# Decoder trunk on eight cores: the order of the work in the first tiles and of q's second rotation, and three choices of PSUM banks

## The chip, the cores and the metric

The kernel runs on the 8 cores of one Trainium2 chip. Each core takes one sequence of the batch of 8, and the cores exchange nothing. The metric is the device time of the slowest core in microseconds (us), the median of several executions. The profile shows one execution on the slowest core, here core 6.

## The reference

Two layers, each with two sub-layers, on x of (8, 2048, 1024) float32:

```python
for l in range(DEPTH):                       # DEPTH = 2
    h = rmsnorm(x, norm_mix_pre[l])
    q, k, v, g_ret, sc_b, sc_c, sc_x, cf_a, cf_b, gate_logits = split(h @ w_in[l])
    qh, kh = rotary(q), rotary(k) * 64 ** -0.5          # 4 heads of 64; v has 4 of 128
    o = head_groupnorm(retention_chunkwise(qh, kh, vh)) # chunks of 128 positions, state carried on
    y_ret = (silu(g_ret) * o) @ w_ret_out[l]
    y_sc = (sc_b * causal_dwconv(sc_c * sc_x, sc_conv_w[l])) @ w_sc_out[l]      # 3 taps
    c = causal_dwconv(cf_a * sigmoid(cf_b), cf_conv_w[l], cf_conv_b[l])         # 31 taps
    y_cf = silu(layernorm(c, cf_ln_g[l], cf_ln_b[l])) @ w_cf_out[l]
    merged = sum of sigmoid(gate_logits)[b] * y_b over the three branches
    x = x + rmsnorm(merged @ w_o[l], norm_mix_post[l])
    h = rmsnorm(x, norm_ffn_pre[l])
    gate, val = split(causal_dwconv(h @ w_up[l], ffn_conv_w[l]))                # 3 taps
    x = x + rmsnorm((silu(gate) * val) @ w_down[l], norm_ffn_post[l])
```

## The kernel before

A core works through four passes `s` = 0 to 3: pass `s` is layer `s % 2` of half `s // 2` of the sequence (1024 positions, 8 tiles of 128). x lies in `X` (8 tiles, float32), the normed and transposed activations in `HT` (bf16). Weights come in blocks, in the order in which they are used, through a ring of 32 KB in each partition; GpSimd (`pool_prog`) issues their loads (L1273), SyncE all others: x, the rope tables, the exchange of halves for the rotary embedding (`exchange`, L1388) and the shifted copies for the 31 taps (L1407).

Each engine has a program of its own, written out by hand in one order (`tensor_prog`, `scalar_prog`, `vector_prog`, `pool_prog`, `sync_prog`), and executes it strictly in that order. Semaphores join them. PSUM has 8 banks of 128x512 float32; `Banks.take` gives them out round robin on TensorE's side and tells which operation must have read a bank before it is written again, and TensorE waits for that one. During the retention part only banks 0 to 5 go round (`banks.size = 6`); banks 6 and 7 are kept for the outputs `o` of the tiles.

The parts of a pass that matter here, in TensorE's order:

- `transposes` (L380) of the tiles of h, evicted into `HT` by ScalarE (`evict`, L748). In pass 0 the tiles of x come by DMA: ScalarE squares each (`square_x`, L742), GpSimd takes the root (`root_x`), VectorE norms it (`pre`, L939).
- `qk` (L394): the projections of k and q, for positions 0 to 511 (`pt` 0) and 512 to 1023 (`pt` 1), 16 matmuls each, evicted by ScalarE (L771). SyncE then exchanges the halves, and VectorE rotates in three steps: `cosine` (L957), `sine` (L965), `rotated` (L973). `decay` (L981) makes q times its decay from it.
- `ret`: eight tiles `i`. Each has v and g (`ret_vg`, L409 and L415, 8 matmuls each), a transpose of k and the scores (`ret_scores`, L425 and L434), one `cf_front(s, j, pt)` (L551, 16 matmuls; ScalarE's tanh L814, VectorE's product L1105) or one `cf_conv` (L566, the 31 taps), the output and the state (`ret_out`, L454, L457, L465), and the transposes of the tile before (`ret_tail`, L475). Scores of tiles 4 to 7 need the second half of k and q rotated. VectorE has for a tile: `ret_front` (L993, L998), `ret_gate` of the tile before (L1051), the product of `cf_front`, `ret_stats` (L1007, L1011), `ret_state` (L1027 writes the state from PSUM, L1035 copies it), `ret_shift` (L1043), and between these the steps of the second rotations.
- `ln` (L580): means (`"m"`) and mean squares (`"e2"`) over the channels, 8 matmuls with a matrix of 1/512 each. Their sources are `CB` (L824) and `CSQ` (L826), which ScalarE evicts from the convolution, `cb` before `csq`; ScalarE ends the retention part with `ret_tail(s, 7)` (L794), and reads the means in L831 and L832.
- `sc`, `merge`, `wo`, `up` and `down`: the rest of the layer.

The second score bank of tile 4, `s1`, is in every pass one that was last given to tile 3's `kv`, so its next write waits for `ret_state(s, 3)`, by its semaphore `rs` (L1027). This is so before and after the change, and stands in this piece of `ret_scores`:

```python
for ab in range(2):
    b, free = banks.take(("s%d" % ab,) + k, ret_dve, k + ("sm%d" % ab,))
    pe.wait_ge(*free)
pe.wait_ge(qk_dve, (s, "rope", "q", i // 4))
```

## Time and profile before

| | us |
|---|---|
| median of 3 executions (lowest, highest) | 2250.89 (2249.1, 2252.64) |
| the profiled execution, its own time | 2249.81 |
| its span on core 6, the slowest | 2248.3 |
| spans of cores 0 to 5 | 2239.1, 2239.5, 2241.9, 2237.1, 2237.3, 2239.4 |
| span of core 7 | 2244.7 |
| granted TensorE clock, mean: core 6; the others | 0.988; 0.990 to 0.993 |
| busy, core 6: TensorE, VectorE, ScalarE, GpSimd | 2140.1, 1281.5, 858.0, 548.3 |

PE is TensorE, DVE VectorE, ACT ScalarE, POOL GpSimd, SP SyncE. Times in rows are us from the span's start. A row of the timeline gives start, length and count of a run of like instructions, and in brackets how long the engine sat idle before it and what released it. A granted clock of 1.00 is TensorE's 2.4 GHz, 0.50 is 1.2 GHz. A row of 16 matmuls of 512 columns takes 3.6 us at the first (with the last one's drain).

### The profile page before, as it was taken

Reading aid. Unit: us, or ns where it says so; the run is one execution under the profiler, and the core shown is the slowest. Engines: PE = TensorE matmul, PEld = TensorE weight load, DVE = VectorE, ACT = ScalarE, POOL = GpSimd, SP = SyncE. Lnnn points to the kernel's source line nnn. Section 1 sums busy time; section 2 is a strip of 40 time slices with the busy share of each in tenths; the row PEclk is TensorE's granted clock in tenths of the full one; section 3 lists DMA queues with packets and bytes.
Section 4 is the critical chain, followed back from the end, with each engine's and each line's share of the span. In section 5 each row is a group of like instructions: output and inputs, shape, how many; then the busy total and the mean of one; then the engine's idle time right before and its main releaser. Section 6 shows DMA issues by size and latency. Waiting matters only on the chain.

```text
span 2248.3 us, 32305 instructions; the slowest of 8 cores (2237.1 to 2248.3 us)
## 1 busy us (share of the span) xinstructions
PE 2140.1 (95%) x11144; PEld 999.3 (44%) x11352; DVE 1281.5 (57%) x1876; ACT 858.0 (38%) x1305; POOL 548.3 (24%) x649
## 2 busy tenths in 40 slices
PE   3899999999999999999989999999999999999998
PEld 2444444444444444444444444444444444444443
DVE  2755447773474445777347354677635734468752
ACT  3352226442335223544234422444324442254431
POOL 1111015442211102444211110344421110034420
PEclk9999999999999999999999999999999999999999
DMA  8644345871155443785335534287503354329511
GB/s 186 135 88 75 69 78 96 143 119 29 38 119 93 74 75 57 136 136 99 108 105 120 103 64 79 42 154 125 106 1 82 91 98 85 72 54 162 104 29 57
DMA packets 56720, 206.92 MB, mean 92 GB/s; under 512 B 9584, under 2 KB 9712, under 8 KB 50416
## 3 DMA queue, kind: packets, MB, share of 16 engines
q0 software_dynamic: 31680, 148.91, 38.9%
q1 hardware_dynamic: 24880, 55.92, 9.0%
q8 instruction: 94, 1.54, 0.3%
q14 instruction: 66, 0.54, 0.1%
HBM read 319.68 MB, written 8.39 MB: 146 GB/s over the span
## 4 chain that ended last, share of the span: by engine, by line
PE 85%; DVE 7%; issue 3%; DMA 2%; ACT 1%; POOL 0%; SPq 0%; DVEq 0%; ACTq 0%; POOLq 0%
PE PS L646 25%; PE PS L597 14%; PE PS L695 13%; PE PS L516 7%; PE PS L609 7%; PE PS L551 5%; PE PS L625 4%; PE PS L566 2%; PE PS L394 2%; DMA X<-x 2%; PE PS L409 2%; PE PS L415 2%; PE PS L380 1%; PE PS L528 1%; DVE arena L924 1%
## 5 line engine op out<-in xcount | busy, mean ns | idle before, releaser
L646 PE MATMUL PS<-HT,RING 128*128 128x512 bf16 x2760 | 608.1, 379 | 15.4 <-ACT HT L748 5.1
L646 PEld LDWEIGHTS PS<-HT,RING 128*128 128x128 bf16 x2816 | 274.4, 98 | 342.4 <-issue 14.8
L597 PE MATMUL PS<-HT,RING 128*128 128x512 bf16 x1504 | 359.9, 379 | 1.7
L864 ACT ACTIVATE arena<-PS,PVt 128x1024 f32<-128x1024 f32 x176 | 195.7, 1114 | 298.0 <-PE PS L646 298.0
L695 PE MATMUL PS<-arena 128*128 128x512 bf16 x1376 | 304.7, 379 | 2.3 <-POOL arena L1348 0.6
L1168 DVE SCALAR_TENSOR_TENSOR arena<-PS,PVt,arena 128x1023 f32<-128x1023 f32 x176 | 225.7, 1282 | 119.8 <-ACT FH L866 71.7
L1348 POOL TENSOR_TENSOR arena<-arena 128x1024 bf16<-128x1024 f32 x88 | 206.9, 2351 | 347.0 <-DVE arena L1171 171.5
L1132 DVE SCALAR_TENSOR_TENSOR arena<-arena,PS 128x512 f32<-128x512 f32 x192 | 132.0, 687 | 254.8 <-PE PS L609 237.8
L854 ACT ACTIVATE arena<-PS 128x512 f32<-128x512 f32 x192 | 113.7, 596 | 357.1 <-PE PS L597 349.1
L1171 DVE SCALAR_TENSOR_TENSOR arena<-PS,PVt,arena 128x1022 f32<-128x1022 f32 x176 | 225.4, 1281 | 18.4
L1273 POOL DMA_DIRECT2D RING<-wst x176 | 100.7, 576 | 543.4 <-PE PS L609 463.4
L597 PEld LDWEIGHTS PS<-HT,RING 128*128 128x128 bf16 x1536 | 150.3, 98 | 181.3
L695 PEld LDWEIGHTS PS<-arena 128*128 128x128 bf16 x1408 | 137.0, 98 | 163.4 <-issue 1.8
L924 DVE TENSOR_TENSOR arena<-PS,GPOST 128x1024 f32<-128x1024 f32 x64 | 78.2, 1221 | 208.5 <-ACT arena L730 208.5
L609 PE MATMUL PS<-arena,RING 128*128 128x512 bf16 x752 | 194.8, 379 | 2.1 <-DVE arena L1079 1.2
L730 ACT ACTIVATE arena<-PS 128x1024 bf16<-128x1024 f32 x64 | 65.5, 1023 | 284.1 <-PE PS L695 239.0
L516 PE MATMUL PS<-HT,RING 128*128 128x512 bf16 x752 | 166.9, 379 | 0.8
L551 PE MATMUL PS<-HT,RING 128*128 128x512 bf16 x506 | 127.2, 408 | 8.1 <-ACT arena L771 7.8
L1286 POOL TENSOR_SCALAR NRM<-NRM 128x1 f32<-128x1 f32 x128 | 48.2, 377 | 328.6 <-ACT arena L730 271.6
L939 DVE SCALAR_TENSOR_TENSOR arena<-X,NRM,GPRE 128x1024 bf16<-128x1024 f32 x64 | 82.0, 1282 | 59.9 <-POOL NRM L1288 58.7
L609 PEld LDWEIGHTS PS<-arena,RING 128*128 128x128 bf16 x768 | 74.6, 98 | 93.2 <-issue 4.5
L516 PEld LDWEIGHTS PS<-HT,RING 128*128 128x128 bf16 x768 | 75.2, 98 | 90.5
(101 smaller groups left out, 2093.4 us busy)
## 6 DMA issues: line engine op xcount, KB each, us to landing
RING<-wst POOLq DMA_DIRECT2D x112, 512.0 KB, 7.7
RING<-wst POOLq DMA_DIRECT2D x32, 1152.0 KB, 10.2
arena<-wst POOLq DMA_DIRECT2D x44, 512.0 KB, 9.6
arena<-arena SPq DMA_DIRECT2D x256, 65.8 KB, 2.6
RING<-wst POOLq DMA_DIRECT2D x16, 1024.0 KB, 9.1
RING<-wst POOLq DMA_DIRECT2D x16, 768.0 KB, 15.2
X<-x SPq DMA_DIRECT2D x16, 512.0 KB, 4.6
arena<-arena SPq DMA_DIRECT2D x64, 128.0 KB, 2.3
```

The lines of the kernel that those rows point to most:

```text
L516: t = pe.e.matmul(PS[:, b, :], lhsT=W[:, kc, c * 128:(c + 1) * 128], rhs=HT[:, kc, pt * 512:(pt + 1) * 512], start=kc == 0, stop=kc == 7)
L551: t = pe.e.matmul(PS[:, b, :], lhsT=W[:, kc, c * 128:(c + 1) * 128], rhs=HT[:, kc, pt * 512:(pt + 1) * 512], start=kc == 0, stop=kc == 7)
L597: t = pe.e.matmul(PS[:, b, :], lhsT=Wg[:, kc, br * 128:(br + 1) * 128], rhs=HT[:, kc, sl], start=kc == 0, stop=kc == 7)
L609: t = pe.e.matmul(PS[:, b, :], lhsT=Wb[:, k4, br * 128:(br + 1) * 128], rhs=AB[br][:, k4, sl], start=k4 == 0, stop=k4 == 3)
L646: u = pe.e.matmul(PS[:, at[gv] + pt, :], lhsT=W[:, kc, gv * 128:(gv + 1) * 128], rhs=HT[:, kc, pt * 512:(pt + 1) * 512], start=kc == 0, st ...
L695: y = pe.e.matmul(PS[:, b + h, :], lhsT=ACTT[:, kc, t * 128:(t + 1) * 128], rhs=WD[:, kc, h * 512:(h + 1) * 512], start=kc == 0, stop=kc = ...
L854: act.e.activation(out=SGM[br], in_=bank(("mg",) + key), func=AF.Tanh, scale=0.5).then_inc(mrg_act.h, mrg_act.inc(key))
L864: a = act.e.activation(out=ACC[j % 2][gv], in_=pair(("up",) + key), func=AF.Copy, scale=PV[:, l, c:c + 1])
L1132: dve.e.scalar_tensor_tensor(out=out, in0=SGM[br], scalar=1.0, in1=bank(("my",) + key), op0=ALU.add, op1=ALU.mult).then_inc(mrg_dve.h, mrg ...
L1168: dve.e.scalar_tensor_tensor(out=acc[:, 1:1024], in0=u[:, 0:1023], scalar=PV[:, l, c + 1:c + 2], in1=acc[:, 1:1024], op0=ALU.mult, op1=ALU ...
L1171: v = dve.e.scalar_tensor_tensor(out=acc[:, 2:1024], in0=u[:, 0:1022], scalar=PV[:, l, c:c + 1], in1=acc[:, 2:1024], op0=ALU.mult, op1=ALU ...
L1348: pool.e.tensor_tensor(out=ACTT[:, j, :], in0=ACC[j % 2][1], in1=ACC[j % 2][0], op=ALU.mult).then_inc(up_pool.h, up_pool.inc((s, j)))
```

## The change

- VectorE: at tile 3, sine and rotation of q's second half stand ahead of `cf_front(2, 1)` and the tile's statistics; before, they stood behind them. At tile 0 `cf_front(1, 0)` moves behind `ret_front(0)` and the decay.
- TensorE: at tile 0, `cf_front(1, 0)` moves from before the scores to behind k's second projection. In pass 0 `cf_front(0, 1)` moves ahead of v and g. k's second projection takes banks 6 and 7; so do the layer norm's means, which now wait for `cb` in place of `csq`.
- ScalarE: in pass 0 the squares of x tiles 4 to 7 stand between the evictions; the eviction of tile 3, of k's and q's first half and of `cf_front(0, 0)` no longer stand behind the square of tile 7. At tile 0 the tanh of `cf_front(1, 0)` follows the eviction of k's second half.
- GpSimd: in pass 0 the fifth and sixth weight block (g and cf1) are issued after the roots of tiles 5 and 6, not 4 and 5.

```diff
--- before.py
+++ after.py
@@ -386,7 +386,7 @@
                 block_ready(s, which)
                 ht_ready(s, "m", pt * 4 + 3)
                 key = (s, which, pt)
-                b, free = banks.take(("qk",) + key, qk_act, key, 2)
+                b, free = banks.take(("qk",) + key, qk_act, key, 2, at=6 if (which, pt) == ("k", 1) else None)
                 for f in free:
                     pe.wait_ge(*f)
                 for c in range(2):
@@ -479,15 +479,18 @@
             def ret(s):
 
 
+
                 banks.size = 6
                 for i in range(8):
+                    if i == 0 and s == 0:
+                        cf_front(s, 0, 1)
                     ret_vg(s, i)
-                    if i == 0:
+                    if i == 0 and s > 0:
                         cf_front(s, 0, 1)
-                        cf_front(s, 1, 0)
                     ret_scores(s, i)
                     if i == 0:
                         qk(s, "k", 1)
+                        cf_front(s, 1, 0)
                     elif i == 1:
                         qk(s, "q", 1)
                     if 1 <= i <= 5:
@@ -571,11 +574,14 @@
 
                 for what, src in (("m", CB), ("e2", CSQ)):
                     key = (s, what)
-                    b, free = banks.take(("ln",) + key, ln_act if what == "m" else ln_dve, (s, "msq") if what == "m" else (s, "var"), 2)
+                    if what == "m":
+                        b, free = banks.take(("ln",) + key, ln_act, (s, "msq"), 2, at=6)
+                    else:
+                        b, free = banks.take(("ln",) + key, ln_dve, (s, "var"), 2)
                     for f in free:
                         pe.wait_ge(*f)
                     for pt in range(2):
-                        pe.wait_ge(cf_act, (s, 3, pt, "csq"))
+                        pe.wait_ge(cf_act, (s, 3, pt, "cb" if what == "m" else "csq"))
                         for j in range(4):
                             t = pe.e.matmul(PS[:, b + pt, :], lhsT=ONEC[:], rhs=src[j][:, pt * 512:(pt + 1) * 512], start=j == 0, stop=j == 3)
                     t.then_inc(ln_mm.h, ln_mm.inc(key))
@@ -868,25 +874,39 @@
                     act.wait_ge(up_dve, (s, j, 0))
                     act.e.activation(out=ACC[j % 2][0], in_=ACC[j % 2][0], func=AF.Silu).then_inc(up_act.h, up_act.inc((s, j, "s")))
 
-            for t in range(8):
+
+            for t in range(4):
                 square_x((0, "m", t))
-                if 1 <= t <= 4:
+                if t >= 1:
                     evict((0, "m", t - 1))
+            evict((0, "m", 3))
             for s in range(NS):
+                if s == 0:
+                    square_x((0, "m", 4))
                 qk(s, "k", 0)
                 if s == 0:
-                    evict((s, "m", 4))
+                    square_x((0, "m", 5))
+                    evict((0, "m", 4))
                 qk(s, "q", 0)
-                evict((s, "m", 6 if s > 0 else 5))
-                cf_front(s, 0, 0)
-                for t in range(7 if s > 0 else 6, 8):
-                    evict((s, "m", t))
+                if s == 0:
+                    square_x((0, "m", 6))
+                    evict((0, "m", 5))
+                    cf_front(s, 0, 0)
+                    square_x((0, "m", 7))
+                    for t in range(6, 8):
+                        evict((0, "m", t))
+                    cf_front(s, 0, 1)
+                else:
+                    evict((s, "m", 6))
+                    cf_front(s, 0, 0)
+                    evict((s, "m", 7))
                 for i in range(8):
                     ret_front(s, i)
                     if i == 0:
-                        cf_front(s, 0, 1)
+                        if s > 0:
+                            cf_front(s, 0, 1)
+                        qk(s, "k", 1)
                         cf_front(s, 1, 0)
-                        qk(s, "k", 1)
                     else:
                         ret_norm(s, i - 1)
                     if i == 1:
@@ -1201,13 +1221,17 @@
                 for i in range(8):
                     if i == 0:
                         cf_front(s, 0, 1)
-                        cf_front(s, 1, 0)
                     ret_front(s, i)
                     if i % 4 == 0:
                         decay(s, i // 4)
                     if i >= 1:
                         ret_gate(s, i - 1)
-                    if 1 <= i <= 5:
+                    if i == 3:
+                        sine(s, "q", 1)
+                        rotated(s, "q", 1)
+                    if i == 0:
+                        cf_front(s, 1, 0)
+                    elif i <= 5:
                         cf_front(s, (i + 2) // 2, i % 2)
                     ret_stats(s, i)
                     ret_state(s, i)
@@ -1218,9 +1242,6 @@
                     elif i == 2:
                         rotated(s, "k", 1)
                         cosine(s, "q", 1)
-                    elif i == 3:
-                        sine(s, "q", 1)
-                        rotated(s, "q", 1)
                     elif i == 4:
                         cf_taps(s, 0, 0)
                     elif i == 5:
@@ -1311,7 +1332,7 @@
             pool.wait_ge(ret_pool, "half")
             for t in range(8):
                 root_x((0, "m", t))
-                if t < 6:
+                if t < 4 or t in (5, 6):
                     load_after(-1, 1)
             load_after(-1)
             for s in range(NS):
```

How rows move, in the programs' own order. VectorE, tiles 3 and 4 of a pass (L1051 or L1071 is tile 2's gate, L1105 or L1125 the product of `cf_front(2, 1)`, L965 and L973 sine and rotation, now L985 and L993), before:

```order
L1051 TENSOR_TENSOR arena<-arena 128x512
L1105 SCALAR_TENSOR_TENSOR arena<-arena,PS 128x512
L1109 COPY GH<-arena 128x30
L1007 BN_STATS SMALL<-PS 128x6 x4
L1011 BN_AGGR SMALL<-SMALL 128x2 x4
L1027 SCALAR_TENSOR_TENSOR RS<-RS,CST,PS 64x128 x4
L1035 CAST RB<-RS 64x2x128 x2
L1043 SCALAR_TENSOR_TENSOR SMALL<-SMALL 128x4
L965 TENSOR_TENSOR arena<-arena 128x1024
L973 TENSOR_TENSOR arena<-arena 128x2x512
L993 TENSOR_TENSOR arena<-PS,CST 128x256
```

and with the change:

```order
L1071 TENSOR_TENSOR arena<-arena 128x512
L985 TENSOR_TENSOR arena<-arena 128x1024
L993 TENSOR_TENSOR arena<-arena 128x2x512
L1125 SCALAR_TENSOR_TENSOR arena<-arena,PS 128x512
L1129 COPY GH<-arena 128x30
L1027 BN_STATS SMALL<-PS 128x6 x4
L1031 BN_AGGR SMALL<-SMALL 128x2 x4
L1047 SCALAR_TENSOR_TENSOR RS<-RS,CST,PS 64x128 x4
L1055 CAST RB<-RS 64x2x128 x2
L1063 SCALAR_TENSOR_TENSOR SMALL<-SMALL 128x4
L1013 TENSOR_TENSOR arena<-PS,CST 128x256
```

The two steps of the rotation moved from behind the tile's small operations to ahead of its product, statistics and state.

TensorE, pass 0, tile 0 (L409 and L415 are v and g, L551 or L554 `cf_front`, L425 and L434 the scores, L394 the projection of k, L457 the tile's output), before:

```order
L409 MATMUL PS<-RING,HT 128x512 x8
L415 MATMUL PS<-RING,HT 128x512 x8
L551 MATMUL PS<-HT,RING 128x512 x32
L425 MATMUL PS<-IDB,arena 128x128 x2
L434 MATMUL PS<-arena 128x128 x4
L394 MATMUL PS<-HT,RING 128x512 x16
L457 MATMUL PS<-arena 128x128 x4
```

and with the change:

```order
L554 MATMUL PS<-HT,RING 128x512 x16
L409 MATMUL PS<-RING,HT 128x512 x8
L415 MATMUL PS<-RING,HT 128x512 x8
L425 MATMUL PS<-IDB,arena 128x128 x2
L434 MATMUL PS<-arena 128x128 x4
L394 MATMUL PS<-HT,RING 128x512 x16
L554 MATMUL PS<-HT,RING 128x512 x16
L457 MATMUL PS<-arena 128x128 x4
```

Of the two `cf_front` of tile 0, one now stands ahead of v and g (in pass 0 alone; in the others it stays behind them) and one between k's projection and the output.

## Rows read from the trace of the kernel before

**Rows 1.** Page: the chain that ended last, by engine.

```profile
PE 85%; DVE 7%; issue 3%; DMA 2%; ACT 1%; POOL 0%; SPq 0%; DVEq 0%; ACTq 0%; POOLq 0%
```

**Rows 2.** Waits of PE: total us, times, longest.

```profile
PE PS L434 <- DVE arena L973: 14.4, 4, 3.9
...
PE PS L580 <- ACT arena L794: 6.1, 2, 3.2
...
PE PS L580 <- ACT arena L826: 2.5, 2, 1.3
```

**Rows 3.** Timeline of PE, pass 1, tiles 3 and 4.

```profile
650.46 0.27 PE L425 MATMUL PS<-IDB,arena 128*128 128x128 bf16 x2
654.24 0.40 PE L434 MATMUL PS<-arena 64*128 64x128 bf16 x4 [3.50 <-DVE arena L973]
654.56 6.23 PE L551 MATMUL PS<-HT,RING 128*128 128x512 bf16 x16
660.63 0.27 PE L454 MATMUL PS<-RB,arena 128*128 128x256 bf16 x1
```

**Rows 4.** Windows of 1 us: busy by engine, granted clock, DMA share, GB/s.

```profile
653.00:654.00 1.00, 0.00 (x0) 0.00 (x0) 1.00 (x1) 0.23 (x1) 0.00 (x0) 0.52 0.75 156
659.00:660.00 1.00, 1.00 (x5) 0.32 (x3) 0.00 (x0) 0.00 (x0) 0.00 (x0) 0.57 0.23 53
```

**Rows 5.** Timeline of DVE, pass 1, tiles 3 and 4.

```profile
645.80 0.68 DVE L1051 TENSOR_TENSOR arena<-arena 128x512 bf16<-128x512 f32 x1
647.15 0.69 DVE L1105 SCALAR_TENSOR_TENSOR arena<-arena,PS 128x512 bf16<-128x512 f32 x1 [0.67 <-ACT arena L814]
...
649.33 1.40 DVE L1027 SCALAR_TENSOR_TENSOR RS<-RS,CST,PS 64x128 f32<-64x128 f32 x4
...
651.55 1.22 DVE L965 TENSOR_TENSOR arena<-arena 128x1024 f32<-128x1024 f32 x1
652.87 1.22 DVE L973 TENSOR_TENSOR arena<-arena 128x1024 bf16<-128x1024 f32 x1
...
655.41 1.21 DVE L981 TENSOR_TENSOR arena<-arena,CST 128x1024 bf16<-128x1024 bf16 x1
```

**Rows 6.** Timeline of PE, layer norm of pass 1: cores 1 and 7.

```profile
693.28 3.61 PE L580 MATMUL PS<-arena,ONEC 128*128 128x512 bf16 x16 [2.86 <-ACT arena L794]
...
696.69 5.19 PE L580 MATMUL PS<-arena,ONEC 128*128 128x512 bf16 x16 [2.87 <-ACT arena L794]
```

**Rows 7.** Timelines of PE, PE, DVE and ACT, core 6, tiles 0 and 1.

```profile
614.16 3.61 PE L394 MATMUL PS<-HT,RING 128*128 128x512 bf16 x16 [1.46 <-DVE arena L1105]
...
1169.67 3.61 PE L394 MATMUL PS<-HT,RING 128*128 128x512 bf16 x16 [1.74 <-DVE arena L1105]
...
1164.40 1.23 DVE L973 TENSOR_TENSOR arena<-arena 128x1024 bf16<-128x1024 f32 x1
...
621.76 0.60 ACT L780 ACTIVATE arena<-PS 128x512 bf16<-128x512 f32 x1 [1.13 <-PE PS L415]
```

**Rows 8.** Timelines of PE and ACT, layer norm of pass 1.

```profile
697.86 4.87 PE L580 MATMUL PS<-arena,ONEC 128*128 128x512 bf16 x15 [3.24 <-ACT arena L794]
...
695.42 0.75 ACT L824 ACTIVATE arena<-PS,PVt 128x512 bf16<-128x512 f32 x1
```

**Rows 9.** Timelines of ACT, DVE and PE, pass 0, the last tile of x.

```profile
48.25 1.06 ACT L742 ACTIVATE arena<-X 128x1024 bf16<-128x1024 f32 x1 [6.58 <-DMA X<-x]
...
55.29 1.94 ACT L748 ACTIVATE HT<-PS 128x1024 bf16<-128x1024 bf16 x2 [0.56 <-PE PS L380]
...
50.67 1.28 DVE L939 SCALAR_TENSOR_TENSOR arena<-X,NRM,GPRE 128x1024 bf16<-128x1024 f32 x1 [6.43 <-POOL NRM L1288]
...
50.46 3.57 PE L551 MATMUL PS<-HT,RING 128*128 128x512 bf16 x8 [7.81 <-ACT arena L771]
...
71.33 0.39 PE L457 MATMUL PS<-arena 128*128 128x128 bf16 x4
```

**Rows 10.** Page: DMA issues, KB each, median us from issue to landing.

```profile
RING<-wst POOLq DMA_DIRECT2D x16, 1024.0 KB, 9.1
...
arena<-arena SPq DMA_DIRECT2D x64, 128.0 KB, 2.3
```

## The prediction

> **What bounds the kernel now.** I read the chain of waits first: 85% of it is PE [rows 1], and the engine is busy for 2140 of 2248 us. So a time counts only if PE stands still for it, or runs its matmuls slower. Then I read PE's waits by what ended them [rows 2]. Four waits of 14.4 us in all, one in each pass, stand before tile 4's scores and end with the rotation of q's second half; four of 8.6 us in all stand before the layer norm's means and end with ScalarE's last evictions. Then I looked at the timeline around each, and at the granted clock by windows.
>
> The clock makes these waits dearer than they look. In pass 1 PE ends tile 4's transposes at 650.7 and stands 3.50 us; the 16 matmuls behind take 6.23 us [rows 3], where the same number takes 3.61 elsewhere [rows 7]. The windows show the granted clock at 1.2 GHz from about 653 to 659 [rows 4]: it falls while PE is idle and comes back some 5 us after PE has resumed. A wait of 3.5 us thus costs 3.5 + 2.6 = 6.1 us.
>
> **The change, part by part.** One execution is the base: 2249.81 us by its own time, 1.1 below the median of the runs.
>
> *1. q's second rotation at tile 3.* Nothing is added; sine and rotation run from 651.55 to 652.87 + 1.22 = 654.1, 2.55 us in all [rows 5]. They now start when tile 2's gate ends, at 647.15 - 0.67 = 646.5 [rows 5], and end at 649.05, before PE has finished tile 4's transposes at 650.7. So the wait for the rotation goes. What is late next: everything that stood ahead of it on VectorE. The product moves from 647.15 to 649.05, by 1.9 (2.55 less the 0.67 us in which VectorE stood idle before), and so do statistics and state. The state's L1027 is the one that tile 4's second score bank waits for; it ended at 649.33 + 1.40 = 650.73 and will end at 652.6. PE therefore does not go on at 650.7 but at about 652.75, and its wait shrinks from 3.50 to 2.0 us, not to nothing: 1.5 us gained per pass. The decay, which tile 4's output needs, follows tile 4's products and ends near 655.2; PE needs it only after the 16 matmuls of `cf_front`, at 656.5, so it is hidden, as are ScalarE's norm and the gate of tile 3, which come 1.9 us later too. If that cover were gone, each us would cost one.
>
> Does the clock stay up in a wait of 2.0 us? The nearest rows on one side are 1.46 and 1.74 us, behind which 16 matmuls took 3.61 us [rows 7]; on the other side 2.86 us with 3.61 behind it on core 1, and 2.87 us with 5.19 on core 7 [rows 6]. So near 2.9 us it goes either way, at 1.7 it stays up. 2.0 is nearest to 1.74, and I take no fall: 6.23 - 3.61 = 2.6 us gained. The bounds are 0 and 2.6 for each pass. Per pass 1.5 + 2.6 = 4.1 us. Pass 2's wait was 3.9, the longest [rows 2], with 0.4 more to gain. Sum of 4 x 4.1 + 0.4: **16.8 us**.
>
> The Trainium skill says, under "TensorE: Matmul & The Clock Gate" in the part on the HAM clock gate, that the gate samples activity on a clock of its own that doesn't start anew with the kernel, so that the point of a change differs from run to run. The two cores with equal waits and unequal matmuls agree with that [rows 6]. It is a rule against this change, since a wait made shorter is then only made luckier; it stands as a rival below.
>
> *2. The layer norm's means.* Their wait in pass 1 is 3.24 us and ends with the last eviction of the retention part [rows 8], because their banks had held that tile's transposes. The 15 rows of 16 matmuls that show take 4.87 us, so this wait too lowered the clock. Now the banks are 6 and 7, free long before, and the sources are the `cb` halves, the later of which is written at 695.42 + 0.75 = 696.2 [rows 8]. Four matmuls of the first half run while it is awaited; then 4 + 8 matmuls at 0.216 us each (3.61 less one drain, over 16) take 2.6 us and end at 698.8. Before, the 16 ended at 697.86 + 4.87 - 0.2 = 702.5. Gain 3.7 us. Pass 2 had the other long wait (6.1 - 3.24 = 2.9 us) [rows 2]: about 0.3 less, 3.4. In passes 0 and 3 the wait was 1.2 to 1.3 us for the last `csq` [rows 2]; there only the order of the halves gains, about 0.6 and 0.5. Sum **8.2 us**. The mean's eviction is not in its way: ScalarE is free for it at 697.2.
>
> *3. k's second projection.* It waited 1.46 us (pass 1; pass 3 has the same) for the product of `cf_front(1, 0)` [rows 7]; in banks 6 and 7 and ahead of `cf_front(1, 0)` it waits for nothing. The output of tile 0 now waits for its eviction, 1.0 us of ScalarE, hidden behind the 16 matmuls of `cf_front(1, 0)`. But the round of the other banks shifts: in passes 1 to 3 q's second projection gets banks that v and g of tile 1 had, and g's eviction ends at 621.76 + 0.60 = 622.4 [rows 7], where the projection started at 621.9. That costs 0.45 us in each of three passes. In pass 2 the scores of tile 0 now come 3.5 us earlier than before and meet q's first rotation, done only at 1164.40 + 1.23 = 1165.6 [rows 7]: PE arrives at 1164.1 and waits 1.5 of the 1.74 us that it no longer waits later. Sum 2 x 1.46 + 0.2 - 3 x 0.45 = **1.8 us**.
>
> *4. Pass 0.* The last tile of x arrives at 48.15 and ScalarE squares it at 48.25 [rows 9]; roots and loads before it may move, this arrival does not, as it hangs on the transfers alone. Before, PE stood 7.81 us until ScalarE, held up behind the square of tile 7, evicted k's first half [rows 9]. Now that work is done long before. But what replaces it is a wait for tile 7 itself: norm from 50.67 to 51.95 [rows 9], transposes 1.0, eviction 0.97, and `HT` is complete at 54.1. PE has been idle from about 45, at the low clock. From there to tile 0's output lie 64 matmuls at 0.216 = 13.8 us, 0.5 for transposes and scores, and the low clock's surcharge, 2.6 as above: the output starts at 71.0, before at 71.33 [rows 9]. Gain **0.3 us**; bounds -1 and +2, since the surcharge was partly paid before this stretch in the kernel before. On cores that got x sooner, VectorE's rotations were the bound, and they gain more, but they are not the slowest core.
>
> The exchanges of k and q (transfers of 128 KB, 2.3 us to landing [rows 10]) are now issued while x still flows, behind it in the same queue of SyncE; I cost them nothing, since x was issued first. At worst two groups of them push tile 7 back: 4.6 us. Moving g's and cf1's issue I cost at nothing as well: g is first read by tile 0, more than 10 us after it will have landed.
>
> The sum: 16.8 + 8.2 + 1.8 + 0.3 = 27.1 us. 2249.81 - 27.1 = 2222.7, and 1.1 more for the median: **2224 us**. Faster and slower mean by over 0.2%, that is 4.5 us, about what a measurement of this kernel can tell from no change.
>
> **The rivals.**
>
> *A, the forecast*: 2224, chance 0.58. For it speaks that every term has a wait in the rows.
>
> *B, the clock falls in the new waits too.* By the skill's rule a 2.0 us wait can be caught. Then 2.6 us of each pass are not gained: 4 x 2.6 = 10.4, 2234 us in all. Rows of 2.86 against it once and 2.87 for it once; the rows at 1.74 against it. Chance 0.15.
>
> *C, x comes sooner.* g's 1024 KB takes 9.1 us to land where it runs alone [rows 10]; if half of that was taken from tiles 6 and 7 of x, its later issue brings tile 7 forward by 4.5 us: 2219 us. The Trainium skill, "DMA: Bandwidth & Descriptors", section "Issuing engines are not separate DMA queues", has transfers of all engines interleave on the same DMA engines, which would give this. Against it: v stands before g in GpSimd's queue, and fills the same share until g's turn comes. Chance 0.07.
>
> *D, the rotation's wait is only exchanged.* If the state of tile 3 ends later than I work out (ScalarE's tanh or the norm hold it), PE still waits near 3.5 us and the clock falls: term 1 gives nothing, and 2241 us are left. Against it: L1027 has 1.5 us to spare by the rows. Chance 0.10.
>
> *E, slower: VectorE never works off the delay.* Its place is tiles 4 to 7 of every pass. VectorE comes 1.9 us later into tile 4; if a tile leaves it no slack, PE waits those 1.9 us at each of the four tiles for the score product or the bank: 4 x 4 x 1.9 = 30.4 us, 3 more than the whole gain, 2254 us. It decides from 1.7 us a tile. For it: VectorE was busy without a break through tiles 2 and 3 but for 0.67 us. Against it: tile 4 drops the two rotation steps, 2.55 us, that tile 3 took over. Chance 0.04.
>
> *F, other waits*, mostly the bank of g and of the decay, or gains of about 5 us less in all on the slowest core: 2229, chance 0.06.
>
> **How the numbers follow.** A, B, C and F lie within 2214 and 2238: A's own range is 2216 to 2230 (terms 2 and 4 and tile 7's arrival each move it by a few us), B's end 2238. D and E are left out, with some of the tails. Faster: A, B, C, D, F give 0.96; I keep 0.94. Same: 0.03, between D and E. Slower: 0.03.
>
> **What would show it.** Right: the four waits before L434 at about 2.0 us, ended by L1047 (the state, formerly L1027), and 16 matmuls of 3.6 us behind them; the means' waits below 0.5 us in all passes; q's second projection waiting 0.4 us for ScalarE's g in passes 1 to 3; tile 0's output of pass 0 near 71. Wrong: granted clocks of 0.50 behind tile 4's scores (B), tile 7 of x squared well before 48 (C), waits near 3.5 us at L434 (D), new waits of VectorE's making in tiles 5 to 7 (E).

## The result

The changed kernel takes 2233.15 us (median of its runs; three lie within 2232.9 to 2233.4), the kernel before 2249.99 us beside it: a ratio of 0.9923, 95% interval 0.9904 to 0.9943. That is 17 us faster; 26 were forecast (2224), and 2233 lies in the range. A later run of both gave 0.9924 (0.9910 to 0.9937). The profiled run took 2233.37 us; core 6 is the slowest again, its span went from 2248.3 to 2231.8 us. In some executions the cores of one die have a much lower mean granted clock than the other die, as in the fourth of the changed kernel (2578 us); ratios, mean spans and counts over cores leave such dies out.

The chain that ended last, from the page of the changed kernel, answers to [rows 1]:

```profile
PE 83%; DVE 8%; issue 3%; DMA 3%; ACT 1%; POOL 0%; SPq 0%; DVEq 0%; ACTq 0%; POOLq 0%
```

PE is still the bound. Its waits on core 6 (total us, times, longest), which answer to [rows 2]:

```profile
PE PS L434 <- DVE RS L1047: 8.9, 4, 2.4
...
PE PS L652 <- DVE arena L1196: 4.2, 2, 2.1
...
PE PS L586 <- ACT arena L830: 1.9, 4, 0.5
PE PS L415 <- DVE arena L1125: 1.6, 1, 1.6
PE PS L394 <- ACT arena L786: 1.5, 3, 0.5
```

The four waits before tile 4's scores fell from 14.4 to 8.9 us and now end with the state of tile 3 (L1047) in place of the rotation. The waits before the means fell from 8.6 to 1.9 us. New are 1.55 us before tile 0's `g` (once, in pass 1), 0.5 us before q's second projection (three times) and 1.05 us before tile 0's scores in pass 2.

**Tile 4.** The timeline of PE, core 6, scores of tile 4 and the 16 matmuls behind them, in passes 0 to 3; it answers to [rows 3]:

```profile
106.87 0.29 PE L434 MATMUL PS<-arena 64*128 64x128 bf16 x4 [2.27 <-DVE RS L1047]
107.10 3.62 PE L554 MATMUL PS<-HT,RING 128*128 128x512 bf16 x16
...
648.91 0.29 PE L434 MATMUL PS<-arena 64*128 64x128 bf16 x4 [2.30 <-DVE RS L1047]
649.27 5.23 PE L554 MATMUL PS<-HT,RING 128*128 128x512 bf16 x16
...
1200.96 0.29 PE L434 MATMUL PS<-arena 64*128 64x128 bf16 x4 [2.36 <-DVE RS L1047]
1201.19 5.30 PE L554 MATMUL PS<-HT,RING 128*128 128x512 bf16 x16
...
1744.93 0.29 PE L434 MATMUL PS<-arena 64*128 64x128 bf16 x4 [2.00 <-DVE RS L1047]
1745.33 3.61 PE L554 MATMUL PS<-HT,RING 128*128 128x512 bf16 x16
```

The waits are 2.0 to 2.4 us, as worked out. But behind two of the four the matmuls take 5.2 to 5.3 us. The windows of PE in pass 1 (us, busy, granted clock, DMA share, GB/s) show why, as [rows 4] did: 1.2 GHz from 649 on, back at 2.4 GHz by 653.

```profile
648.00:649.00 1.00, 0.09 (x4) 1.00 0.41 101
649.00:650.00 1.00, 0.92 (x6) 0.58 0.51 118
650.00:651.00 1.00, 1.00 (x4) 0.50 0.52 124
...
653.00:654.00 1.00, 1.00 (x6) 1.00 0.50 120
```

VectorE at tile 3 of the same pass, against [rows 5]: sine and rotation now run at 642.27, the product, the statistics and the state behind them, and the state's last piece ends at 648.66, which releases the scores.

```profile
642.27 1.22 DVE L985 TENSOR_TENSOR arena<-arena 128x1024 f32<-128x1024 f32 x1
643.59 1.23 DVE L993 TENSOR_TENSOR arena<-arena 128x1024 bf16<-128x1024 f32 x1
644.73 0.68 DVE L1125 SCALAR_TENSOR_TENSOR arena<-arena,PS 128x512 bf16<-128x512 f32 x1
...
647.26 1.40 DVE L1047 SCALAR_TENSOR_TENSOR RS<-RS,CST,PS 64x128 f32<-64x128 f32 x4
```

**The means**, pass 1: PE, against [rows 8]. The wait is 0.54 us where it was 3.24.

```profile
688.88 3.91 PE L586 MATMUL PS<-arena,ONEC 128*128 128x512 bf16 x16 [0.54 <-ACT arena L830]
```

**The shifted banks.** PE in pass 1 (tile 0's `g`, q's second projection) and in pass 3 (tile 0's `v`), against [rows 7], VectorE's product that `g` waits for, and, last, tile 0's `v` in pass 1 of the kernel before:

```profile
600.39 1.89 PE L415 MATMUL PS<-RING,HT 128*128 128x512 bf16 x8 [1.55 <-DVE arena L1125]
...
617.80 3.61 PE L394 MATMUL PS<-HT,RING 128*128 128x512 bf16 x16 [0.51 <-ACT arena L786]
...
1694.76 1.89 PE L409 MATMUL PS<-RING,HT 128*128 128x512 bf16 x8 [0.39 <-ACT arena L820]
...
599.59 0.65 DVE L1125 SCALAR_TENSOR_TENSOR arena<-arena,PS 128x512 bf16<-128x512 f32 x1
...
601.84 1.89 PE L409 MATMUL PS<-RING,HT 128*128 128x512 bf16 x8 [0.39 <-ACT arena L814]
```

So the wait of 0.39 us before `v` is not new: it stood in pass 1 and stands in pass 3.

**Pass 0.** ScalarE's square of x's last tile, then PE, against [rows 9]. The tile comes at 49.20 (before 48.25), PE waits 5.74 and 1.37 us for it in place of 7.81 us for k's eviction, and tile 0's output starts at 71.26, before at 71.33.

```profile
49.20 1.06 ACT L748 ACTIVATE arena<-X 128x1024 bf16<-128x1024 f32 x1 [3.80 <-DMA X<-x]
...
53.05 1.01 PE L380 MATMUL PS<-IDB,arena 128*128 128x128 bf16 x8 [5.74 <-DVE arena L959]
55.44 5.19 PE L554 MATMUL PS<-HT,RING 128*128 128x512 bf16 x16 [1.37 <-ACT HT L754]
...
71.26 0.39 PE L457 MATMUL PS<-arena 128*128 128x128 bf16 x4
```

**Where the 16.5 us of core 6 came from.** I compared when the same matmuls start in the two timelines of PE; the growth of the lead from one to the next is what a stretch gave. Tile 4's wait with the matmuls behind it gave 4.0, 2.2, 2.7 and 4.0 us in the four passes, the means 0.5, 3.5, 3.0 and 0.2. The last column is the same in the mean of the eight cores.

| term | forecast | core 6 | mean of 8 cores |
|---|---|---|---|
| 1, rotation | 16.8 | 12.8 | 9.7 |
| 2, means | 8.2 | 7.3 | 6.4 |
| 3, k's second projection and the round of banks, with the start of the pass | 1.8 | -0.7 | 0.5 |
| 4, pass 0 | 0.3 | -0.1 | 0.4 |
| not foreseen: the feed-forward stages | 0 | -2.7 | -1.0 |
| sum | 27.1 | 16.5 | 16.0 |

The last line is two falls of the clock on core 6. In pass 1 PE's 32 matmuls at the start of the feed-forward stage take 8.75 us behind a wait of 1.26 us; in its other passes 7.07, and so they did in the kernel before. The next wait is 0.7 us shorter for it, so 1.0 us is lost:

```profile
904.44 8.75 PE L652 MATMUL PS<-HT,RING 128*128 128x512 bf16 x32 [1.26 <-ACT HT L754]
914.11 2.10 PE L652 MATMUL PS<-HT,RING 128*128 128x512 bf16 x9 [0.91 <-DVE arena L1191]
```

In pass 3 the clock stands at 1.2 GHz from 2008 to 2011 behind the next wait, 2.09 us, which the kernel before has too, on core 6 without a fall: 1.7 us lost. The same row of the changed kernel and of the kernel before, and the changed kernel's window (us, busy, granted clock, DMA share, GB/s):

```profile
2007.52 139.98 PE L652 MATMUL PS<-HT,RING 128*128 128x512 bf16 x640 [2.09 <-DVE arena L1196]
...
2025.65 138.29 PE L646 MATMUL PS<-HT,RING 128*128 128x512 bf16 x628 [2.09 <-DVE arena L1176]
...
2008.00:2011.00 3.00, 3.00 (x8) 0.50 1.01 156
```

Over all profiles it falls behind 55 of the 191 waits of 2.09 us at that place, in the kernel before on five of eight cores in pass 2, in the changed kernel on one core in pass 2 and three in pass 3. So that part of core 6's loss is luck and not the edit's.

Line 3 holds 1.0 us of core 6 that no bank explains, and that is not there in the mean of the cores. At the start of pass 2 PE waits 0.57 us longer for the norm of x's last tile (before 4.49 us, here 5.06), and the 8 matmuls of `v` behind it take 3.47 us, before 3.01:

```profile
1146.92 1.01 PE L380 MATMUL PS<-IDB,arena 128*128 128x128 bf16 x8 [5.06 <-DVE arena L959]
1147.73 3.47 PE L409 MATMUL PS<-RING,HT 128*128 128x512 bf16 x8
```

### The profile page after: what moved, and what is told of

Same layout as the page of the kernel before. It is cut to its first block, busy times and chain, and to the rows that moved or that the text cites. A ratio compares the mean times of both kernels' runs of the same rounds, so it can differ in the third digit from the quotient of the medians.

```text
span 2231.8 us, 32527 instructions; the slowest of 8 cores (2217.8 to 2231.8 us)
## 1 busy us (share of the span) xinstructions
PE 2146.4 (96%) x11352; PEld 996.7 (45%) x11352; DVE 1280.7 (57%) x1876; ACT 859.0 (38%) x1305; POOL 548.5 (25%) x649
## 4 chain that ended last, share of the span: by engine, by line
PE 83%; DVE 8%; issue 3%; DMA 3%; ACT 1%; POOL 0%; SPq 0%; DVEq 0%; ACTq 0%; POOLq 0%
PE PS L652 25%; PE PS L603 14%; PE PS L701 14%; PE PS L519 7%; PE PS L615 7%; PE PS L631 4%; PE PS L554 3%; DMA X<-x 2%; PE PS L394 2%; PE PS L415 1%; PE PS L409 1%; PE PS L569 1%; DVE arena L944 1%; PE PS L531 1%; DMA RING<-wst 1%
## 5 line engine op out<-in xcount | busy, mean ns | idle before, releaser
L554 PE MATMUL PS<-HT,RING 128*128 128x512 bf16 x512 | 120.7, 391 | 1.6 <-ACT HT L754 1.4
## 6 DMA issues: line engine op xcount, KB each, us to landing
RING<-wst POOLq DMA_DIRECT2D x16, 768.0 KB, 16.5
```

What stands on the lines that cost most here:

```text
L554: t = pe.e.matmul(PS[:, b, :], lhsT=W[:, kc, c * 128:(c + 1) * 128], rhs=HT[:, kc, pt * 512:(pt + 1) * 512], start=kc == 0, stop=kc == 7)
```

## The experiments

The time of a run is that of its slowest core, which changes from run to run. So I also give the mean span of a core over the runs compared, less that of the kernel before in the same comparison; its standard error is 0.3 to 0.9 us (1.5 for the second run without pass 0). For the changed kernel it is -18.0.

### One part at a time

**rot_only**: the kernel before, and in VectorE's loop

```diff
+                    if i == 3:
+                        sine(s, "q", 1)
+                        rotated(s, "q", 1)
                     if 1 <= i <= 5:
                         cf_front(s, (i + 2) // 2, i % 2)
...
-                    elif i == 3:
-                        sine(s, "q", 1)
-                        rotated(s, "q", 1)
```

> The kernel before with one edit: at tile 3 VectorE runs sine and rotation of q's second half ahead of the product and the statistics. Theory (the terms are independent, and the state's bank is what ends the wait): the four waits before tile 4's scores shrink from 3.5-3.9 to 2.0-2.4 us, ended by the state; on core 6 term 1 alone, as measured in the changed kernel (12.8 us with two clock falls of 1.6 us each, 16.0 with none, 9.6 with four): 2237, between 2234 and 2240.5. Rival (the rotation pays only together with the other banks): the waits stay over 3 us or new ones stand in tiles 5 to 7, 2244 or more.

Measured: 2251.08 against 2258.05 us, ratio 0.9959 (0.9933 to 0.9986); mean span -7.7 us. It missed 2237, that is 12.8 us gained: on the chip of these runs the kernel before is 7 us slower too, and the gain itself is only 7 to 8 us. The waits are those of the changed kernel: 2.27, 2.31, 2.37 and 2.01 us on core 6. From tile 2's to tile 5's scores, summed over the passes, this run gains 8.9 us in the mean of the eight cores, the changed kernel 9.7; core 6's 12.8 was a large value of it. PE's waits, the same on core 6 and on the slowest:

```profile
PE PS L434 <- DVE RS L1027: 9.0, 4, 2.4
```

The rival is out: no wait before tile 4's scores is over 2.4 us. That chip's extra time shows in the middle of each feed-forward stage. The windows of PE on core 0 (columns as above):

```profile
370.00:376.00 6.00, 6.00 (x30) 1.00 1.04 208
376.00:392.00 16.00, 15.82 (x62) 0.83 1.03 173
```

**means_only**: the kernel before, with the edits of `ln` alone.

> The kernel before with one edit: the layer norm's means in banks 6 and 7, waiting for the cb halves. Theory (a fixed bank also moves the round of the others): the means' waits fall below 0.6 us in all passes, worth 0.5, 3.5, 3.0 and 0.2 us on core 6; but in pass 1 the round now gives the squares' sums the same banks 6 and 7, so they wait for the means' two evictions of 1.02 us, about 2.1 us: 7.2 - 2.1 = 5.1 us, 2245. Rival (the term is additive, the round does not matter): no wait of 2 us before the sums of squares in pass 1, and 7.2 us gained, 2243. Rival 2 (the clock gave most of it): the falls stay elsewhere, under 3 us, 2247 or more.

Measured: 2255.95 us, ratio 0.9981 (0.9952 to 1.0009), not told from no change; mean span -1.7. The interaction is there. PE in pass 1, core 6, the last part of the means and the sums of squares:

```profile
691.88 1.97 PE L583 MATMUL PS<-arena,ONEC 128*128 128x512 bf16 x7 [0.76 <-ACT arena L827]
696.03 3.27 PE L583 MATMUL PS<-arena,ONEC 128*128 128x512 bf16 x8 [2.18 <-ACT arena L835]
```

The squares' sums wait 2.18 us for the means' second eviction, on all eight cores, and on six of the eight the clock falls behind it: 8 matmuls take 2.6 to 3.5 us, where 1.9 is the full speed. So the new wait takes back nearly all of pass 1's gain. The additive rival is out, and my 5.1 was still too high, since it left out this fall.

**k1_only**: the kernel before, with

```diff
-                b, free = banks.take(("qk",) + key, qk_act, key, 2)
+                b, free = banks.take(("qk",) + key, qk_act, key, 2, at=6 if (which, pt) == ("k", 1) else None)
```

and `cf_front(s, 1, 0)` behind it on the three engines.

> The kernel before with one edit: k's second projection in banks 6 and 7 and ahead of the first half of cf1 on TensorE, ScalarE and VectorE. Theory (what it gives comes mostly from the shifted round of the banks): its own two waits of 1.46 us go, 0.5 us before q's second projection comes in passes 1 to 3, pass 2 waits 1.1 us more for q's first rotation: 0.3 us net; and the layer norm's means get other banks by the shift: free in passes 1 and 2 (about 3 us gained in each), those of tile 7's transposes in pass 3 (a wait near 3.2 us, about 3 us lost). In sum about 3 us gained, 2247. Rival (a fixed bank is local, as my term 3 had it): 1 to 2 us gained, the means' waits unchanged at 3.2 in pass 1 and 2.9 in pass 2. Rival 2 (it costs, as in the changed kernel): 2251.

Measured: 2260.47 us, ratio 0.9988 (0.9958 to 1.0017), not told from no change; mean span -1.4, where 3 were forecast. The banks of the means moved as worked out: core 6 waits 1.3 us in pass 1, for the last squares (before 3.24, for the bank), and in pass 3, where it had waited 1.2 us for the last squares, now for tile 7's eviction:

```profile
1799.24 4.97 PE L580 MATMUL PS<-arena,ONEC 128*128 128x512 bf16 x15 [2.94 <-ACT arena L794]
```

The rival that a fixed bank is local is out. The three parts alone sum to -10.8 us; together, in the next run, they give -13.5. The difference of 2.7 is some two standard errors, so its size is uncertain; that each part moves the round of the banks for the others is in the rows: the waits of 2.18 and 2.94 us above stand in neither of the runs of the whole change.

**no_pass0** and **no_pass0_again**: the changed kernel without the edits of pass 0.

> The changed kernel with the edits of pass 0 undone (ScalarE's order in the first tiles, the second half of cf0 behind v and g on TensorE, the order of GpSimd's loads). Theory (x's last tile bounds the start in either order, the work is only exchanged): tile 0's output of pass 0 at 71.3 against 71.26 in the changed kernel, the time the same within 1 us, 2233. Rival (other cores than core 6 gained from it, and the slowest core is now another): 2 to 4 us lost, 2236. Rival 2 (the earlier loads and exchanges cost something that hid a gain or a loss later in pass 0): tile 4's scores of pass 0 move by over 1 us.

> The changed kernel with the edits of pass 0 undone, once more, since its first run stood on a chip where the clock dips in the feed-forward stages and half of its profiled cores were disturbed. The changed kernel is 18.0 us below the kernel before in the mean span of a core, and 16.7 us in the median. Theory (term 4: the start is bound by x's last tile in either order): 17 to 18 us below before in the mean span, tile 2's scores of pass 0 within 0.5 us of the changed kernel's in the mean of the cores. Rival (cores on which x comes early gain from it): 15 to 16 us, tile 2's scores of pass 0 later by 1.5 to 2.5 us in the mean, and on core 6 by nothing.

Measured: ratios 0.9931 (0.9904 to 0.9958) and 0.9930 (0.9917 to 0.9943), mean spans -13.5 and -13.4 us, against -18.0. The second theory falls, its rival holds in direction and goes further: undoing pass 0 costs 4.5 us in the mean. In the second run tile 2's scores on cores 0 to 3 start at 85.7 us in the mean, in the changed kernel's two profiles at 83.3 and 84.3, in the kernel before at 84.1. PE's waits from 40 to 100 us on core 2, which the changed kernel does not have:

```profile
PE PS L434 <- DVE arena L976: 3.3, 1, 3.3
PE PS L425 <- DVE arena L976: 1.7, 1, 1.7
```

They wait for VectorE's first rotations. That of k starts at 57.26 there (first row, L976), and at 53.00 on the same core of the changed kernel run again (second, L993):

```profile
57.26 1.23 DVE L976 TENSOR_TENSOR arena<-arena 128x1024 bf16<-128x1024 f32 x1
```

```profile
53.00 1.23 DVE L993 TENSOR_TENSOR arena<-arena 128x1024 bf16<-128x1024 f32 x1
```

So, beside the other parts, the order of pass 0 accounts for some 2 us of the 4.5. The rest stays open: both runs fell on chips where the clock stands at 0.81 for stretches, and the difference may be theirs.

### What still holds tile 4, and what the banks cost

**after_again** is the changed kernel.

> The changed kernel itself, as the yardstick for the three runs beside it and for the runs with single parts. On the chip of those runs the kernel before takes 2257 us, with the clock at 0.81 for some 15 us in the middle of each feed-forward stage. Theory: without the part of pass 0 the gain there was 13.5 us in the mean span of a core; the whole change gives 13 to 17 (the part of pass 0 nothing, or up to 3 us on the cores where x comes early). Rival (the part of pass 0 costs): under 13.

Measured: 2234.14 against 2250.80 us, mean span -18.0. The gain is just above the theory's 13 to 17, and the rival is out.

**g_bank**: the changed kernel, with

```diff
-                b, free = banks.take(("g",) + k, ret_act, k + ("g",))
+                at = 6 if i == 0 and s > 0 else 7 if i == 1 else None
+                b, free = banks.take(("g",) + k, ret_act, k + ("g",), at=at)
+                banks.g += at is not None
```

> The changed kernel with other banks for g: bank 6 at tile 0 (passes 1 to 3), bank 7 at tile 1. Theory (the shifted round of the banks is what made term 3 a loss): the wait of 1.55 us before tile 0's g in pass 1 goes, and so do the waits of 0.5 us before q's second projection in passes 1 to 3; 3.0 us less than the changed kernel. Rival (VectorE's first rotations are late all the same, and the scores of tile 0 wait in its place): under 1 us, with a longer wait before the scores of tile 0.

Measured: 2230.33 us, ratio 0.9909 (0.9895 to 0.9922); mean span -20.9, 2.9 us less than the changed kernel. Both kinds of wait, the 1.55 us before `g` and the 0.5 us before q's second projection, are gone from the list on every core. They make 3.1 us, so the shifted round is what term 3 lost.

**early_k**: the changed kernel, with

```diff
-                    if i == 3:
+                    if i == 1:
+                        cosine(s, "k", 1)
+                        sine(s, "k", 1)
+                        rotated(s, "k", 1)
+                    elif i == 3:
                         sine(s, "q", 1)
                         rotated(s, "q", 1)
```

and these three left out at the ends of tiles 1 and 2.

> The changed kernel, with cosine, sine and rotation of k's second half moved from the ends of tiles 1 and 2 to tile 1, ahead of the product of cf1's second half, where VectorE stands idle for 5.2 us. Theory (the wait before tile 4's scores is VectorE's backlog, which ends in the state of tile 3): VectorE comes 3.7 us earlier into tiles 2 and 3, and the state of tile 3 ends at or before the transposes of tile 4; the four waits of 2.0 to 2.4 us fall below 0.4, and with them the falls of the clock behind them, some half of which happen now: 8.7 + 2 x 1.65 = 12 us less than the changed kernel. Rival (the product is needed at once, or k's exchange isn't there yet at tile 1): new waits for the banks of the product in tile 1 or 2, the waits before tile 4 still over 1 us, 3 us gained or less. Rival 2 (the clock falls somewhere else instead): the waits are gone, but under 8 us are gained.

Measured: 2225.70 us, ratio 0.9883 (0.9868 to 0.9898), mean span -25.7: 7.7 us less, not 12. The waits did not go, they fell to 1.45 to 1.8 us (1.96 on two cores in one pass). First VectorE at tile 1 in the changed kernel, core 6, which is idle for 5.2 us; then, in this run, VectorE and, last, PE in pass 1:

```profile
625.73 0.69 DVE L1125 SCALAR_TENSOR_TENSOR arena<-arena,PS 128x512 bf16<-128x512 f32 x1 [5.22 <-ACT arena L820]
```

```profile
619.45 1.22 DVE L977 TENSOR_TENSOR arena<-arena 128x1024 f32<-128x1024 f32 x1
...
637.29 1.22 DVE L977 TENSOR_TENSOR arena<-arena 128x1024 f32<-128x1024 f32 x1
...
640.14 1.22 DVE L985 TENSOR_TENSOR arena<-arena 128x1024 f32<-128x1024 f32 x1
641.47 1.23 DVE L993 TENSOR_TENSOR arena<-arena 128x1024 bf16<-128x1024 f32 x1
...
645.14 1.40 DVE L1047 SCALAR_TENSOR_TENSOR RS<-RS,CST,PS 64x128 f32<-64x128 f32 x4
...
646.79 0.29 PE L434 MATMUL PS<-arena 64*128 64x128 bf16 x4 [1.80 <-DVE RS L1047]
```

k's steps fill the idle time at tile 1 (619.45). But q's three still stand between tile 2's shift and tile 3's product (637.29 to 642.6). "Backlog" was the wrong word: tile 3's own work is what is late. By the profiles each pass gains 1.15 us before tile 4's scores, half of it the shorter wait and half tile 2's output, which no longer waits for its scores, and some 0.6 us behind them, from the clock: of the 64 waits before tile 4 in this run and the next it fell behind 2.

**best**: g_bank and early_k in one.

> Both edits together, k's rotation early and g's other banks. Theory (they are at different places and add): 15 us less than the changed kernel, 30 less than before. Rival (PE's earlier arrival at tile 4 brings back part of the wait for the state): 12 us or less.

Measured: 2222.46 us, ratio 0.9869 (0.9851 to 0.9887), mean span -29.2: 11.2 less than the changed kernel, not 15. 7.7 and 2.9 make 10.6, so the two add within the error; what was off is early_k's own size.

**s1_bank**: the changed kernel, with

```diff
-                    b, free = banks.take(("s%d" % ab,) + k, ret_dve, k + ("sm%d" % ab,))
+                    late = (ab, i) == (1, 4)
+                    b, free = banks.take(("s%d" % ab,) + k, ret_dve, k + ("sm%d" % ab,), at=6 if late else None)
+                    banks.g += late
```

> The changed kernel, with tile 4's second score bank at 6 (free since tile 2's norm) in place of the round's, which the state of tile 3 frees. Theory (that bank is all that holds the scores): the four waits of 2.0 to 2.4 us before tile 4's scores go to nothing, and tile 4's output waits in their place for the decay, which stands behind the state on VectorE: about 1.6 us (1.3 in pass 3). 0.7 us gained per pass, and the falls of the clock, about half of four at 1.65 us, since a wait of 1.6 us does not bring them: 6 us less than the changed kernel, about 2228 where before takes 2251. Rival (VectorE itself is what is late, and a wait of the same length comes back at tile 4's output): 2 us gained or less, with a wait over 2.0 us there.

Measured: 2226.74 us, ratio 0.9900 (0.9885 to 0.9915), mean span -22.3: 4.3 us less than the changed kernel, not 6. The wait before tile 4's scores is gone on every core, and this one stands in its place in PE's list:

```profile
PE PS L456 <- DVE arena L1003: 6.0, 4, 1.6
```

It is the decay, with the forecast's lengths. So the bank decides where PE waits, and VectorE's lateness in tile 3 how long: a freed bank alone moves most of the wait on.

**spread**: the best so far, with q's cosine at the end of tile 1, `sine` at `i == 2` and `rotated` at `i == 3`, both ahead of the product.

> The best so far, with q's cosine at the end of tile 1, its sine ahead of tile 2's product and its rotation ahead of tile 3's product. In the run with k's rotation early the wait before tile 4's scores was still 1.8 us, since three steps of q's rotation (3.7 us) stand between tile 2's shift and tile 3's product. Theory: q's exchange has landed before the end of tile 1, two of the three steps (2.4 us) fill idle time of tiles 1 and 2, the state of tile 3 ends 1.9 us earlier, and the four waits of 1.45 to 1.8 us fall below 0.3: 6 us less than the best so far. Rival (q's exchange is late: it stands behind sixteen transfers of SyncE): VectorE stands idle at the end of tile 1, tile 2's output waits for its scores, and nothing or a loss comes of it.

Measured: 2216.80 us, ratio 0.9853 (0.9838 to 0.9868), mean span -32.8: 3.6 less than the best so far, not 6. q's exchange is there in time, the rival is out; the wait is 0.55 to 0.6 us in passes 0 and 1 and 0.25 in passes 2 and 3, where I had less than 0.3 in all. PE and VectorE, pass 1:

```profile
638.27 0.29 PE L436 MATMUL PS<-arena 64*128 64x128 bf16 x4 [0.59 <-DVE RS L1049]
...
636.62 1.39 DVE L1049 SCALAR_TENSOR_TENSOR RS<-RS,CST,PS 64x128 f32<-64x128 f32 x4
```

**spread_bank**: with s1_bank's edit too.

> The same with tile 4's second score bank at 6 as well. Theory: what is left of the wait before tile 4's scores after the spread is below 0.3 us, so the bank adds at most 1 us; the time as in the run beside it. Rival (the spread's wait is still over 1 us): this one is 3 us or more faster than it.

Measured: 2214.24 us, ratio 0.9840 (0.9826 to 0.9855), mean span -34.5: 1.7 less than spread, where at most 1 was forecast, by an error of some 0.7. No wait is left before tile 4's scores. This is the fastest, 35 us below the kernel before and some 17 below the changed one.

## Why the prediction was off by nine microseconds

The forecast's own range, A's, ended at 2230; 2233 lies between it and B's 2234, and the signs of both were seen: the right waits, and the low clock behind half of them.

**Term 1: the wait was right, the clock was not.** The reasoning that the state of tile 3 is late next gave 2.0 us, and 2.0 to 2.4 were measured. The step that failed is "2.0 is nearest to 1.74, and I take no fall". Counted over all profiles, cores and passes, tile 4's 16 matmuls run slowed behind (the last two lines are the kernels with the rotation still in its old place):

| wait before tile 4's scores | slowed | of |
|---|---|---|
| 1.4 to 1.8 us | 2 | 62 |
| 2.0 to 2.4 us | 94 | 178 |
| 2.8 to 2.9 us | 2 | 4 |
| 3.5 to 3.9 us | 89 | 92 |

At 2.0 to 2.4 us it is a toss. Two falls of 1.65 us were to be expected in four passes, and two came: 3.3 of the 4.0 us missed; the rest is waits 0.3 us longer than worked out in three of the passes. Rival B had all four waits caught, at 10.4 us; half of it held, in falls. The price of a fall was core 6's too: the forecast took 2.6 us for each pass, which is what that core paid before in all four; in the mean of the eight cores a pass paid 1.7 us before and pays 0.7 now. So the mean core gains only 9.7 us in all. The Trainium skill, "TensorE: Matmul & The Clock Gate", part on the HAM clock gate, has the point of a change differ from run to run; the traces agree, with 94 of 178 waits of nearly one length caught.

**Term 2** was 0.9 us too large on core 6, and core 6 had a longer wait than the rest: in the mean of the eight cores the start of the means moved by 0.6, 2.4, 2.2 and 0.6 us. means_only shows what I had taken for granted: in pass 1 the term is there only because the other edit moves the round so that the squares' sums find free banks.

**Term 3** came to nothing: -0.7 us on core 6 and 0.5 in the mean, where 1.8 were forecast. The gain of 2 x 1.46 and the price of 0.45 us at q's second projection were right (0.5 measured), and so was the wait for q's first rotation in pass 2 (1.05 us, 1.5 forecast). What was missing is in "the round of the other banks shifts": I followed the round to q's projection and stopped. It also gives tile 0's `g` in pass 1 the bank that VectorE's product frees (1.55 us), and it moves a wait of 0.39 us before tile 0's `v` from pass 1 to pass 3. Pass 1 so gives 1.46 - 0.51 - 1.55 + 0.39 = -0.2 us, as measured. g_bank gives 2.9 us back, the 1.55 and the three waits of 0.5 that the forecast had priced. Core 6 loses 1.0 us more at the start of pass 2.

**Term 4** was right on core 6 (tile 0's output at 71.26, 71.0 forecast), and the mechanism too: x's last tile is the bound there. As the value of the edit it was too small: beside the other parts, undoing it costs some 2 us at the start, since cores that get x sooner then wait for VectorE's rotations. The prediction names them and leaves them out, as not the slowest; but which core is slowest changes from run to run.

**Not foreseen**: 2.7 us in the feed-forward stages of core 6, 1.0 in the mean: one fall behind 1.26 us, told below, and one behind a wait of 2.09 us that both kernels have. Rival C is out (x came 1 us later, not sooner), D is out (2.3 us, not 3.5), E is out: the one wait of VectorE's making in tiles 5 to 7, 0.42 us before tile 6's output, stands in the kernel before as well.

## What to carry to other kernels

Where buffers are handed out in a round, an edit that takes one user out of it moves every later user, in every pass; print who frees each buffer before and after, for all of them, before an edit is called local. A wait of PE that is halved is not half paid back: price it with the clock's odds at its new length, and prefer the edit that brings it to a length behind which few falls come (here 2 of 62 at 1.4 to 1.8 us). And read a forecast's prices from all cores: the slowest core of a profile can be the one that pays most for them (here 2.6 us a pass behind the old wait, 1.7 in the mean). When an engine's step is moved up to end a wait, what it is moved ahead of becomes the wait: put it into idle time of the same engine (here VectorE's 5.2 us at tile 1) instead.

## What the hardware showed that I had not expected

**The clock at the feed-forward stage.** 32 matmuls behind a wait of 1.26 us at its start take 8.75 us in place of 7.07 in 58 cases of 216 in passes 1 and 2; in passes 0 and 3 the same wait was followed by it in none of 216. One thing differs there: in passes 1 and 2 the transposes just ahead have waited 0.5 to 0.6 us for VectorE, in passes 0 and 3 0.2 us. It can't be all, since the kernel before and rot_only have that wait too and not one fall in 32 cases. So the length of the last wait alone does not decide; what does stays open, and no run here was made for it.

**A third level.** On the chip of the single parts the granted clock stands at 0.81 for some 15 us in each feed-forward stage, with PE busy throughout (the windows under rot_only). It costs 2 to 3 us each, and the kernel before takes 7 us longer on that chip. The Trainium skill, "TensorE: Matmul & The Clock Gate", Part 1, tells of a peak-current limiter that takes a die to 13/16 (0.8125) of the clock when three or more of its cores run dense matmuls, and holds it while the load lasts. The level agrees. The duration doesn't: here eight cores run matmuls 95% of the time, and the mean clock of a core is 0.99; in the changed kernel's two profiles the level does not occur on any core.
